# The front of the expert layers: token-major logits, a choice by pairwise comparison, and one-hot products for the first pair of experts

## Chip, core and metric

The kernel runs on one core of a Trainium2 chip. The metric is the time of one execution on the device in microseconds (us). TensorE is the matrix engine (PE in the rows, PEld its weight loads), VectorE is DVE, ScalarE is ACT, GpSimd is POOL, and SyncE (SP) issues most of the transfers.

## What is computed

One inference step of a small hybrid decoder: 256 prompt tokens and 8 sample tokens, 264 in all, model width 1024. Layer one mixes tokens with a gated MLP, layer two with block-sparse attention over a paged cache, and each is followed by a mixture of experts. The change touches the part of that mixture which decides where each token goes, and fetches the rows:

```python
def hier_moe(x, norm_g, w_rg, b_rg, w_re, b_re, w_gate, w_up, w_down):
    h = rms_norm(x, norm_g)
    lg = h @ w_rg + b_rg                       # 4 groups
    g_sel = argmax(lg); p_grp = max(softmax(lg))
    le = (h @ w_re + b_re).reshape(..., 4, 4)  # 4 experts in each group
    top_v, top_i = top_k(le[g_sel], 2)
    w_top = softmax(top_v) * p_grp
    for e in range(16):                        # gates: w_top at the two chosen experts, 0 elsewhere
        he = silu(h @ w_gate[e]) * (h @ w_up[e])
        y = y + gates[e] * (he @ w_down[e])
```

All data is float32. The three matrices of an expert have 2 MB each, so that one mixture of experts reads 100 MB of weights.

## The kernel before

The program is written out by hand for each engine, in five instruction streams that meet at semaphores; an engine carries out its own stream in order. Features lie on partitions (`xT`: 8 tiles of 128 features x 264 tokens) except where a step needs tokens on partitions.

**The mixer's end.** The output projection makes the 8 feature tiles one after the other on TensorE (L1047 in layer one, L1448 in layer two); VectorE adds each to `xT` (L1559, L1901), ScalarE squares it (L675) and makes `hT`, the row times the norm's gain (L677). Two tiles behind, TensorE runs `sum_and_route` for each: a product with a matrix of ones (L916) that sums the squares over features, with the sum on all 128 partitions, and one with the 20 router columns (L925).

**The expert front (`moe`, before its branch).** ScalarE takes the root of the sums (L679), VectorE the reciprocal `rstd` of 128x264 (L1491) and the logits times `rstd` (L1564); TensorE turns those to token-major (L1080) and VectorE adds the bias. Then VectorE chooses in a chain of small dependent operations on tokens x (3 token tiles x 4 or 16): three times `argmax` (L1582 to L1586), once for the group and twice for the experts, up to `chose` (L1605). Beside that GpSimd multiplies the 8 tiles of `hT` by `rstd` (L614), TensorE turns them to rows (24 turns, L1092), ScalarE copies the rows out of PSUM to `hr` (L718) and stores them to `h_rows` in HBM (L723). From `chose` TensorE counts each token's place within its expert (L1099 to L1102), VectorE makes the gates, the ranks and for each pair of experts a one-hot matrix `hot` of tokens x 128 slots (64 for each expert, L1632); `owners` (L1110) is a product of `hot` with token numbers and gates. GpSimd then clears a buffer (L620) and fetches the pair's 128 rows from `h_rows` with an indirect DMA (L623); `turn_rows` (L1118) turns them to feature-major in two PSUM banks, and ScalarE (L733) and VectorE (L1647) copy the halves to `hg`. `keep_clock` (L1059) are products of the identity that nobody reads.

**The pairs.** Eight pairs of experts follow in order. TensorE makes gate and up with the pair's two experts in the two column halves of its array (L1213, 64 instructions a pair), the previous pair's scatter (L1194), turns of the hidden rows (L1224), `owners` and `turn_rows` for pairs further on, and down (L1241). The weights go through a ring of 8 slots of 2 MB. SP issues their loads in a fixed order, each behind a wait for the product that frees its slots: gate and up of pair 0 long before, down of pair 0 and gate of pair 1 when the mixer's projection is through (L452), up and down of pair 1 in halves while pair 0's gate and up run (L471), gate of pair 2 after down of pair 0, up of pair 2 after up of pair 1, down of pair 2 after down of pair 1, and so on. Where a token count of an expert exceeds 64, another branch handles all tokens; the data here doesn't take it.

Of the kernel before, what the change touches and what calls it, by code (L numbers as in the profile page):

```python
# [25 lines left out]
P = 128  # L26
# [30 lines left out]
def const_layout():  # L57

    at, off = {}, 0
    for name, n in [("ident", P), ("ones", P), ("earlier", P), ("causal", 3 * P), ("iota", CAP),  # L60
                    ("cos", 3 * ROT), ("sin", 3 * ROT), ("pick", 2 * NBLK), ("sum4", NS), ("first", EPG), ("blk", NBLK), ("valid", 3), ("token", 3)]:
        at[name] = (off, n)
        off += n
# [3 lines left out]
def constants():  # L67
# [15 lines left out]
    put("iota", np.tile(np.arange(CAP), (P, 1)))  # L83
# [16 lines left out]
    put("first", np.tile(np.arange(EPG) - 9.0, (P, 1)))  # L100
# [37 lines left out]
def program(nc, a, o):  # L138

    ctx = ExitStack()  # L140
    with ctx:
# [24 lines left out]
        rms, rstd = roots[:, 0, :], roots[:, 1, :]  # L166
        mixed = roots
# [40 lines left out]
        gr = region(2112, 2, D)  # L208
# [20 lines left out]
        gm, pg, mn, m1, m2, e2, w1, w2 = (small(3) for _ in range(8))  # L229
        ohg, oh1, oh2, leg, le2, cand, ex = (small(3, 4) for _ in range(7))  # L230
        prod16 = small(3, 16)
# [50 lines left out]
        def rows_of(half):  # L282

            return dr[:, 4 * half:4 * half + 4, :], PB[4 + half][:, :].rearrange("q (k p) -> q k p", k=4)

# [91 lines left out]
        def pair_of(name):  # L377
            return [sem(f"{name}{l}") for l in L2]

        lgT_out, lgT_made, lg_out, hr_out, hr_kept = (sem(n) for n in ["lgT_out", "lgT_made", "lg_out", "hr_out", "hr_kept"])  # L380
# [4 lines left out]
            "soft_in", "soft_out", "chose_made", "rank_out", "many_set", "moe_done"])  # L385
        gate_out, up_out, down_out = (pair_of(n) for n in ["gate_out", "up_out", "down_out"])
# [181 lines left out]
        def _(pool):  # L568
# [41 lines left out]
            def moe(l):  # L610
                pool.wait_ge(rstd_made, 2 * l + 1)
                pool.dma_start(places, a["consts"][:, CN:CN + T]).then_inc(g_load, 16)
                for k in range(KT):
                    nc.gpsimd.tensor_tensor(hT[:, k, :], hT[:, k, :], rstd, ALU.mult).then_inc(h_made, 1)  # L614

                def gather(i, b):

                    if i >= 2:
                        pool.wait_ge(turned[l], 2 * i - 2)
                    nc.gpsimd.memset(gr[:, b, :], 0.0).then_inc(cleared, 1)  # L620
                    pool.wait_ge(cleared, 1 + l * NPAIR + i + 1)
                    pool.wait_ge(owner_made[l], i + 1)
                    pool.indirect_dma_start(gr[:, b, :], None, h_rows[l],  # L623
                                            bass.IndirectOffsetOnAxis(row_of[b][:, 0:1], 0),
                                            bounds_check=T - 1, oob_is_err=False).then_inc(gr_load[l][b], 16)
                pool.wait_ge(h_stored, 48 * (l + 1))
                gather(0, 0)
# [1304 lines left out]
```

## Time and profile before

| | us |
|---|---|
| median of 3 runs (lowest, highest) | 1044.71 (1041.49, 1046.93) |
| span of the profiled execution | 1044.4 |
| last addition of the mixer to the first expert product, layer one | 219.14 to 254.06 |
| the same, layer two | 775.17 to 806.11 |
| last expert product, layer one and layer two | about 485 and 1031 |

The page of the profile gives busy time by engine, the span in 40 slices (the granted TensorE clock and the share of busy DMA engines among them), and the chain of work that ended last. The timeline lists merged instructions in order of time: start, length, engine, line, operation, output and inputs, count, and in brackets how long the engine had been idle before and what ended that. The table of windows gives busy time of each engine in a stretch. A TensorE product in float32 stands as two instructions, a turn as one.

### The profile page before, as it was taken

How to read it: one execution, taken by the hardware profiler on the slowest of the kernel's cores; microseconds unless marked ns; L12 is line 12 of the kernel's file. 1: busy time of each engine (PE TensorE's matmuls, PEld its weight loads, DVE VectorE, ACT ScalarE, POOL GpSimd, SP SyncE). 2: the span in 40 equal slices, each digit the busy share in tenths (PEclk: the TensorE clock that was granted, in tenths of full speed). 3: DMA queues.
4: the chain of work that ended last, by engine and by line, in shares of the span. 5: the costliest groups of instructions: out<-in, count | busy, mean ns of one | idle time of the engine just before them, and what ended most of it. 6: DMA issues, size and time to landing. Idle time of an engine off the chain costs nothing.

```text
span 1044.4 us, 12585 instructions
## 1 busy us (share of the span) xinstructions
PE 940.2 (90%) x4275; PEld 530.7 (51%) x4275; DVE 397.8 (38%) x1828; ACT 159.0 (15%) x400; POOL 67.6 (6%) x93
## 2 busy tenths in 40 slices
PE   6999999986999989898999989766996999989897
PEld 5888888755444444334343434334665344434334
DVE  2144540042133322014787856887124133322014
ACT  2102010020000000002323220223322000000001
POOL 3000200021000000000000000000003000000000
PEclk9999999985999999999998999766997999999999
DMA  9903637054989999999768999998623989999991
GB/s 364 379 30 106 211 128 310 0 226 159 401 326 427 421 422 418 418 419 390 289 233 318 400 339 401 411 410 356 276 107 138 385 327 428 419 421 421 416 420 69
DMA packets 63071, 327.42 MB, mean 314 GB/s; under 512 B 6312, under 2 KB 6536, under 8 KB 52120
## 3 DMA queue, kind: packets, MB, share of 16 engines
q1 hardware_dynamic: 57392, 312.56, 74.6%
q0 software_dynamic: 4720, 11.77, 3.5%
q10 hardware_dynamic: 896, 2.30, 0.6%
q8 instruction: 34, 0.56, 0.2%
q14 instruction: 29, 0.24, 0.1%
HBM read 324.14 MB, written 6.52 MB: 317 GB/s over the span
## 4 chain that ended last, share of the span: by engine, by line
PE 76%; DVE 10%; DMA 6%; issue 5%; ACT 1%; SPq 1%; POOL 1%; ACTq 0%; DVEq 0%; POOLq 0%
PE bank L1213 20%; PE bank L993 11%; PE bank L1241 9%; PE bank L1297 7%; PE bank L1047 6%; DMA ring<-in_moe_w_gate 5%; DVE ring L1747 4%; PE bank L1194 4%; PE bank L1448 3%; PE bank L1412 2%; PE bank L1314 2%; DVE xT L1690 1%; PE bank L1118 1%; PE bank L988 1%; PE bank L1273 1%
## 5 line engine op out<-in xcount | busy, mean ns | idle before, releaser
L1213 PE MATMUL bank<-ring,arena 128*64 128x512 f32 x1024 | 235.6, 616 | 22.5 <-issue 20.7
L1213 PEld LDWEIGHTS bank<-ring,arena 128*64 128x64 f32 x1024 | 85.2, 142 | 170.0 <-issue 167.9
L993 PE MATMUL bank<-arena,ring 128*128 128x264 f32 x512 | 120.5, 393 | 0.1
L1241 PE MATMUL bank<-ring,arena 128*64 128x512 f32 x512 | 113.4, 595 | 2.0 <-ACT arena L754 2.0
L1747 DVE CUSTOM_DVE_ANT_0 ring<-ring,bank 128x128 f32<-128x128 f32 x512 | 110.9, 281 | 8.9 <-PE bank L1314 7.6
L993 PEld LDWEIGHTS bank<-arena,ring 128*128 128x128 f32 x512 | 96.8, 192 | 16.4
L1697 DVE TENSOR_TENSOR arena<-arena,bank 128x512 f32<-128x512 f32 x16 | 11.0, 688 | 246.3 <-PE bank L1213 246.3
L1297 PE MATMUL bank<-ring,arena 128*128 128x512 f32 x192 | 94.9, 645 | 1.2 <-ACT arena L862 1.2
L1241 PEld LDWEIGHTS bank<-ring,arena 128*64 128x64 f32 x512 | 36.2, 137 | 67.9 <-issue 65.5
L1194 PE MATMUL bank<-arena 128*128 128x264 f32 x256 | 63.4, 393 | 1.8 <-ACT arena L759 1.7
L1297 PEld LDWEIGHTS bank<-ring,arena 128*128 128x128 f32 x192 | 37.8, 205 | 53.5 <-issue 50.6
L1047 PE MATMUL bank<-arena,ring 128*128 128x264 f32 x256 | 58.6, 388 | 0.0
L1194 PEld LDWEIGHTS bank<-arena 128*128 128x128 f32 x256 | 46.8, 190 | 22.6 <-issue 11.4
L1690 DVE TENSOR_TENSOR xT<-xT,bank 128x264 f32<-128x264 f32 x128 | 54.7, 428 | 7.8 <-PE bank L1194 6.4
L1047 PEld LDWEIGHTS bank<-arena,ring 128*128 128x128 f32 x256 | 48.1, 190 | 10.1 <-DVE xT L1559 2.2
L1716 DVE COPY arena<-bank 128x512 f32<-128x512 f32 x16 | 11.1, 692 | 88.1 <-PE bank L1241 88.1
L1747 DVE DVE_READ_ACCUMULATOR2_ANT arena<- 128x1 f32 x512 | 41.6, 81 | 0.0
L754 ACT ACTIVATE arena<-bank 128x512 f32<-128x512 f32 x16 | 9.6, 597 | 191.7 <-PE bank L1224 191.7
L623 POOL DMA_INDIRECT arena<-h_rows,row_of x16 | 16.1, 1009 | 307.9 <-DVE arena L1643 305.5
L1412 PE MATMUL bank<-ring,arena 128*32 128x512 f32 x256 | 34.4, 686 | 0.0
L1448 PE MATMUL bank<-arena,ring 128*128 128x264 f32 x128 | 30.1, 391 | 0.5 <-issue 0.5
L1448 PEld LDWEIGHTS bank<-arena,ring 128*128 128x128 f32 x128 | 23.8, 190 | 6.6 <-DVE xT L1901 2.2
(245 smaller groups left out, 844.0 us busy)
## 6 DMA issues: line engine op xcount, KB each, us to landing
ring<-in_moe_w_gate SPq DMA_DIRECT2D x32, 2048.0 KB, 21.4
ring<-in_moe_w_up SPq DMA_DIRECT2D x28, 2048.0 KB, 18.4
ring<-in_moe_w_down SPq DMA_DIRECT2D x28, 2048.0 KB, 14.4
ring<-in_cache_k SPq DMA_DIRECT2D x64, 512.0 KB, 8.1
ring<-in_cache_v SPq DMA_DIRECT2D x64, 512.0 KB, 6.7
ring<-in_a_w_in SPq DMA_DIRECT2D x7, 2048.0 KB, 34.2
ring<-in_a_w_out SPq DMA_DIRECT2D x4, 2048.0 KB, 8.1
ring<-in_moe_w_up SPq DMA_DIRECT2D x8, 1024.0 KB, 6.8
```

What stands on the lines that cost most here:

```text
L623: pool.indirect_dma_start(gr[:, b, :], None, h_rows[l], bass.IndirectOffsetOnAxis(row_of[b][:, 0:1], 0), bounds_check=T - 1, oob_is_err=Fa ...
L993: return mm(bank[:, 0:T], slot(base + k // 2, 2)[:, k % 2, j * P:(j + 1) * P], hT[:, k, :], start=(k == 0), stop=(k == KT - 1))
L1047: last = mm(PB[j % 2][:, 0:T], slot(c // 4, 4)[:, c % 4, j * P:(j + 1) * P], vT[:, c, :], start=(c == 0), stop=(c == CT - 1))
L1194: last = mm(y_bank(i, j)[:, 0:T], dr[:, j, :], sT, start=True, stop=True)
L1213: last = mm(bank[64 * e:64 * e + 64, :], hg[:, int(odd), k, CAP * e:CAP * (e + 1)], slot(base + e, KT)[:, k, :], start=(k == 0), stop=(k = ...
L1241: last = mm(PB[4 + half][64 * e:64 * e + 64, :], heT[:, f, CAP * e:CAP * (e + 1)], slot(down[0] + e, FT)[:, f, 512 * half:512 * (half + 1) ...
L1297: last = mm(PB[u % 2][:, :], h[:, k, t * P:(t + 1) * P], slot(W_QKV[m][half], KT)[:, k, :], start=(k == 0), stop=(k == KT - 1))
L1314: mm(PB[6 + half][:, :], bc(ident[0:NS, s:s + 1], [NS, P]), q_s[0:NS, 512 * half:512 * (half + 1)], start=True, stop=True).then_inc(qb_out, 1)
L1412: last = mm(PB[4][32 * q:32 * q + 32, :], pe4[:, c, g, :], W[:, v_slot, (g % 4) * D + 512 * half:(g % 4) * D + 512 * (half + 1)], start=(g ...
L1448: last = mm(PB[j % 2][:, 0:T], slot(W_O[h // 4], 4)[:, h % 4, j * P:(j + 1) * P], aT[:, h, :], start=(h == 0), stop=(h == H - 1))
L1690: v.tensor_tensor(xT[:, j, :], xT[:, j, :], y_bank(i, j)[:, 0:T], ALU.add).then_inc(moe_done if isinstance(i, int) and i == NPAIR - 1 else ...
L1747: last = v.tensor_tensor_reduce(kb, kb, PB[6 + half][:, i * P:(i + 1) * P], 1.0, 0.0, ALU.mult, ALU.add, sc[:, c, g, h:h + 1])
```

## The change

Both expert fronts are rewritten; the pairs after the first keep their way.

- *Sums and routing.* `sum_and_route` makes only 32 copies of the sum, in columns 0 to 31 of the array, and the router's product in columns 32 to 51, into one bank. VectorE copies those 52 rows out without scaling, TensorE turns them, and root and reciprocal are taken token-major on 3 values a partition; the scaling joins the bias in one operation for each token tile.
- *Rows.* GpSimd no longer scales `hT`. TensorE turns the unscaled `hT` inside the mixer's loop (`turn_h`, the same 24 turns), the rows of a token tile in two banks, and ScalarE scales by `rstd` in its copies to `hr`.
- *Choice.* All 15 groups of four logits are compared pair by pair in three operations on 240 elements; the counts of lost comparisons give the group, the chosen two and the best. One exponential on 60 elements replaces two. The gates are made after the ranks.
- *First pair.* `first_rows` makes pair 0's feature-major rows directly: 24 products of `hr` with `hot`, in the place of its gather and turns. `owners(0, 0)` moves behind pair 0's up product. The gathers of the other pairs stay; the buffer is cleared once and not before each gather.
- `keep_clock` has 8 and 3 products in the place of 10 and 12.

```diff
             def sum_and_route(l, sq, k):
-                sum_square(2 * l, sq, k)
+                pe.wait_ge(sq_made, KT * 2 * l + k + 1)
+                mm(PB[2][0:32, 0:T], ones[:, 0:32], sq[:, k, :], ..., tile_position=(0, 0))
-                last = mm(PB[3][0:NGRP + NE, 0:T], wr[:, l, k, :], xT[:, k, :], ...)
+                last = mm(PB[2][32:32 + NGRP + NE, 0:T], wr[:, l, k, :], xT[:, k, :], ..., tile_position=(0, 32))
+            def turn_h(l, k):
+                pe.wait_ge(hx_made, HX + KT * l + k + 1)
+                for t, (t0, n) in enumerate(TILES):
+                    if t < 2 or k < KT // 2:
+                        tr(row_bank(t, k // 4)[0:n, (k % 4) * P:(k % 4 + 1) * P], hT[:, k, t0:t0 + n], ident)
+                if k == KT - 1:
+                    for i in range(KT // 2, KT):
+                        last = tr(row_bank(2, 1)[0:NS, (i % 4) * P:(i % 4 + 1) * P], hT[:, i, 2 * P:T], ident)
+                    last.then_inc(hr_out, 1)
...
             # TensorE, front
+                def first_rows():
+                    pe.wait_ge(hr_kept, 6 * l + 6)
+                    pe.wait_ge(hot_made[l], 1)
+                    for k in range(KT):
+                        for t, (t0, n) in enumerate(TILES):
+                            last = mm(PB[k // 4][:, (k % 4) * P:(k % 4 + 1) * P], hr[0:n, t, k * P:(k + 1) * P], hot[0:n, 0, t, :],
+                                      start=(t == 0), stop=(t == 2))
+                        if k % 4 == 3:
+                            last.then_inc(first_out, 1)
-                pe.wait_ge(hr_kept, 6 * l + 6)
-                owners(0, 0)
-                owners(1, 1)
-                keep_clock(12)
                 pe.wait_ge(many_set, l + 1)
                 flag = pe.value_load(many[P - 1:P, 0:1], min_val=0, max_val=T)
+                first_rows()
+                owners(1, 1)
...
             # ScalarE, front
-                        nc.scalar.activation(hr[...], PB[4 + i % 4][...], ACT.Copy)
+                        nc.scalar.activation(hr[...], row_bank(t, half)[...], ACT.Copy, scale=rstd_tok[0:n, t:t + 1])
...
             # VectorE, front
+                link(v.tensor_tensor(duel, bc(fours.unsqueeze(2), all44), bc(fours.unsqueeze(3), all44), ALU.subtract))
+                link(v.tensor_tensor(won, duel, bc(const("beats").unsqueeze(1), [P, 3 * 5, EPG * EPG]), ALU.is_ge))
+                link(v.tensor_reduce(lost, won, AX.X, ALU.add))
+                link(v.tensor_tensor(ohg, lost[:, :, 0:NGRP], bc(const("valid").unsqueeze(2), s34), ALU.is_lt))
+                v.scalar_tensor_tensor(out=in_groups(chose), in0=losses, scalar=2.0, in1=of_group(ohg),
+                                       op0=ALU.is_lt, op1=ALU.mult).then_inc(chose_made, 1)
...
             # GpSimd, front
-                for k in range(KT):
-                    nc.gpsimd.tensor_tensor(hT[:, k, :], hT[:, k, :], rstd, ALU.mult).then_inc(h_made, 1)
-                    if i >= 2:
-                        pool.wait_ge(turned[l], 2 * i - 2)
-                    nc.gpsimd.memset(gr[:, b, :], 0.0).then_inc(cleared, 1)
+                pool.wait_ge(hot_made[l], 1)
+                nc.gpsimd.memset(gr, 0.0).then_inc(cleared, 1)
                 pool.wait_ge(h_stored, 48 * (l + 1))
-                gather(0, 0)
                 gather(1, 1)
...
             # TensorE, pair 0
+                        else:
+                            owners(0, 0)
+                        if first:
+                            turn_rows(0, 1)
                         if not (isinstance(i, int) and i >= NPAIR - 2):
                             owners(i + 2, int(odd))
```

Where instructions stand, at two places. The first is TensorE in layer one's expert front, from the end of the mixer's sums to the end of the front. Before, with L1059 the identity products, L1080 the logits' turns, L1092 the rows' turns, L1099 to L1102 the counts and L1110 the owners:

```order
L1059 MATMUL bank<-consts 128x128 x10
L1080 MATMUL bank<-consts,arena 128x20 x2
L1080 MATMUL bank<-consts,arena 8x20
L1092 MATMUL bank<-consts,arena 128x128 x8
L1092 MATMUL bank<-consts,arena 8x128 x4
L1092 MATMUL bank<-consts,arena 128x128 x8
L1092 MATMUL bank<-consts,arena 8x128 x4
L1099 MATMUL bank<-arena,consts 128x48
L1100 MATMUL bank<-arena,consts 128x32
L1102 MATMUL bank<-arena,consts 128x16
L1110 MATMUL bank<-arena 128x3 x6
L1059 MATMUL bank<-consts 128x128 x12
```

After, with L950 and L953 the last of the rows' turns, L1109 the logits' turns, L1116 to L1119 the counts, L1089 the identity products, L1151 the read of the largest count for the branch, and L1128 the one-hot products:

```order
L950 MATMUL bank<-consts,arena 128x128 x4
L953 MATMUL bank<-consts,arena 8x128 x4
L1109 MATMUL bank<-consts,arena 128x52 x2
L1109 MATMUL bank<-consts,arena 8x52
L1089 MATMUL bank<-consts 128x128 x8
L1116 MATMUL bank<-arena,consts 128x48
L1117 MATMUL bank<-arena,consts 128x32
L1119 MATMUL bank<-arena,consts 128x16
L1089 MATMUL bank<-consts 128x128 x3
L1151 TENSOR_LOAD many
L1151 ISA x2
L1128 MATMUL bank<-arena 128x128 x24
```

Most of the rows' turns have moved up into the mixer's loop, the read of the count stands ahead of the one-hot products, and only one of the owners' products is left in the front, behind them.

The second place is VectorE in the same front, from the mixer's last addition on. Before, with L1491 the reciprocal, L1564 the scaled logits, L1570 and L1572 the bias and L1582 to L1588 the group's choice, which is the first third of the chain up to `chose`:

```order
L1491 RECIPROCAL roots<-roots 128x264
L1564 TENSOR_TENSOR arena<-bank,roots 20x264
L1566 COPY arena<-consts 128x6
L1567 MEMSET arena 128x60
L1570 TENSOR_TENSOR arena<-bank,rbias 128x40
L1572 TENSOR_TENSOR arena<-bank,rbias 8x20
L1582 TENSOR_REDUCE arena<-arena 128x3
L1583 TENSOR_TENSOR arena<-arena 128x12
L1584 TENSOR_TENSOR arena<-arena,consts 128x12
L1585 TENSOR_REDUCE arena<-arena 128x3
L1586 TENSOR_TENSOR arena<-arena 128x12
L1588 TENSOR_TENSOR arena<-arena 128x12
```

After, with L1606 the copy of sums and logits, L1611 the reciprocal, L1614 scale and bias, L1628 to L1631 the comparisons, L1632 the group and L1634 `chose`:

```order
L1606 COPY arena<-bank 52x264
L1607 COPY arena<-consts 128x6
L1608 MEMSET arena 128x60
L1611 RECIPROCAL rstd_tok<-rms_tok 128x3
L1614 SCALAR_TENSOR_TENSOR arena<-bank,rstd_tok,rbias 128x20 x2
L1614 SCALAR_TENSOR_TENSOR arena<-bank,rstd_tok,rbias 8x20
L1628 TENSOR_TENSOR arena<-arena 128x240
L1629 TENSOR_TENSOR arena<-arena,consts 128x240
L1631 TENSOR_REDUCE arena<-arena 128x60
L1632 TENSOR_TENSOR arena<-arena,consts 128x12
L1634 SCALAR_TENSOR_TENSOR arena<-arena 128x48
L1638 TENSOR_REDUCE arena<-arena 128x3
```

The wide reciprocal is gone, and `chose` stands 10 instructions behind the copy; before, `chose` (L1605) stood 28 instructions behind the reciprocal.

## Rows read from the trace of the kernel before

**Rows 1.** Timeline, layer one, mixer's last addition to the first expert product

```profile
219.14 0.43 DVE L1559 TENSOR_TENSOR xT<-xT,bank 128x264 f32<-128x264 f32 x1 [7.89 <-PE bank L1047]
...
221.98 0.48 ACT L679 ACTIVATE roots<-bank,eps 128x264 f32<-128x264 f32 x1 [1.54 <-PE bank L916]
...
225.24 5.64 POOL L614 TENSOR_TENSOR arena<-arena,roots 128x264 f32<-128x264 f32 x8
...
225.81 5.10 DVE L1583 TENSOR_TENSOR arena<-arena 128x12 f32<-128x12 f32 x1
...
228.49 1.72 ACT L718 ACTIVATE arena<-bank 128x512 f32<-128x512 f32 x3 [4.52 <-PE bank L1092]
...
234.56 0.53 ACTq L723 DMA_DIRECT2D h_rows<-arena  x1
...
235.40 0.21 DVE L1605 TENSOR_TENSOR arena<-arena,consts 128x48 f32<-128x48 f32 x1
...
245.77 0.95 POOL L620 MEMSET arena<- 128x1024 f32 x1 [14.89 <-DMA h_rows<-arena]
...
254.06 8.23 PE L1213 MATMUL bank<-ring,arena 128*64 128x512 f32 x24 [0.83 <-issue]
```

**Rows 2.** Timeline, layer two, the same stretch

```profile
775.17 0.43 DVE L1901 TENSOR_TENSOR xT<-xT,bank 128x264 f32<-128x264 f32 x1 [4.33 <-PE bank L1448]
...
791.41 0.21 DVE L1605 TENSOR_TENSOR arena<-arena,consts 128x48 f32<-128x48 f32 x1
...
804.19 1.09 PE L1118 MATMUL bank<-consts,arena 128*128 128x128 f32 x8 [1.10 <-issue]
```

**Rows 3.** Chain that ended last: start us, us, what; gate and up of pair 0

```profile
254.06 16.83 PE bank L1213 x64
...
803.09 1.10 issue
806.11 13.97 PE bank L1213 x64
```

**Rows 4.** Windows: busy us (count) of PE, PEld, DVE, ACT, POOL; PEclk, DMA share, GB/s

```profile
227.00:231.00 4.00, 2.83 (x15) 1.69 (x15) 3.96 (x2) 1.67 (x3) 3.88 (x6) 0.74 1.03 415
255.00:259.00 4.00, 4.00 (x12) 2.22 (x10) 0.00 (x0) 0.00 (x0) 0.00 (x0) 0.50 0.02 4
259.00:263.00 4.00, 4.00 (x20) 2.41 (x18) 0.00 (x0) 0.00 (x0) 0.00 (x0) 0.92 0.36 76
788.00:792.00 4.00, 0.47 (x4) 0.33 (x2) 3.26 (x19) 2.55 (x6) 0.00 (x0) 0.59 0.64 262
```

**Rows 5.** Timeline of SP's issues, expert weights

```profile
260.61 4.24 SPq L471 DMA_DIRECT2D ring<-in_moe_w_up  x4
...
307.89 0.94 SPq L452 DMA_DIRECT2D ring<-in_moe_w_down  x2
...
857.09 0.94 SPq L452 DMA_DIRECT2D ring<-in_moe_w_down  x2
```

**Rows 6.** Timeline, the mixer's loop in layer one, two feature tiles

```profile
203.40 7.39 PE L1047 MATMUL bank<-arena,ring 128*128 128x264 f32 x32
...
211.72 7.39 PE L1047 MATMUL bank<-arena,ring 128*128 128x264 f32 x32
```

**Rows 7.** Timeline, rows whose durations price the new operations

```profile
222.42 2.50 PE L1059 MATMUL bank<-consts 128*128 128x128 f32 x20
...
231.89 0.23 DVE L1591 TENSOR_TENSOR arena<-arena 128x48 f32<-128x48 f32 x1 [0.16 <-DVE arena L1588]
...
235.66 0.66 PE L1099 MATMUL bank<-arena,consts 128*128 128x48 f32 x2 [2.55 <-DVE arena L1605]
...
238.35 0.55 DVE L1632 TENSOR_TENSOR arena<-consts,arena 128x384 f32<-128x384 f32 x1
...
242.14 4.76 PE L1059 MATMUL bank<-consts 128*128 128x128 f32 x24
```

**Rows 8.** DMA issues: KB each, median us to landing

```profile
arena<-h_rows,row_of POOLq DMA_INDIRECT x16, 9.3
```

More of the change, by code:

```diff
@@ L82, in constants @@
     put("causal", np.concatenate([m, np.zeros((P, P)), m], 1))
-    put("iota", np.tile(np.arange(CAP), (P, 1)))
+    put("iota", np.tile(np.arange(CAP) + 1.0, (P, 1)))
     half = ROT // 2
@@ L99, in constants @@
     put("pick", s)
-    put("first", np.tile(np.arange(EPG) - 9.0, (P, 1)))
+    j = np.arange(EPG)
+    least = np.where(j[None, :] < j[:, None], 0.0, np.where(j[None, :] > j[:, None], np.finfo(np.float32).tiny, 3e38))
+    put("beats", np.tile(least.reshape(1, EPG * EPG), (P, 1)))
     put("blk", np.tile(np.arange(NBLK) + 1.0, (P, 1)))
@@ L228, in small @@
             return region(ro - n, *shape)
-        gm, pg, mn, m1, m2, e2, w1, w2 = (small(3) for _ in range(8))
-        ohg, oh1, oh2, leg, le2, cand, ex = (small(3, 4) for _ in range(7))
-        prod16 = small(3, 16)
+        gm, pg, m1, share = (small(3) for _ in range(4))
+        ohg = small(3, 4)
+        best, e20, lost = small(3, 16), small(3, NGRP + NE), small(3, NGRP + NE)
         gates = small(3, 16)
@@ L1211, in pair @@
                             for k in range(KT):
+                                if first and k == KT // 2:
+                                    pe.wait_ge(first_hi, FIRST_HG + l + 1)
                                 for e in range(2):
@@ new lines, in moe @@
+                dve.wait_ge(rstd_made, 2 * l + 1)
+                for t, (_, n) in enumerate(TILES):
+                    ran(v.scalar_tensor_tensor(out=lg[0:n, t, :], in0=PB[2][0:n, t * by_token + 32:t * by_token + 32 + NGRP + NE],
+                                               scalar=rstd_tok[0:n, t:t + 1], in1=bias[0:n], op0=ALU.mult, op1=ALU.add))
+                settle()
+                lgg, lge = lg[:, :, 0:NGRP], lg[:, :, NGRP:]
+                lge44 = lge.rearrange("p t (g j) -> p t g j", g=4)
@@ L1627, in onehot, with slots_of @@
-                def onehot(i, b):
-                    if not (isinstance(i, int) and i < 2):
-                        dve.wait_ge(owner_out[l], i - 1)
-                    v.tensor_copy(marks[:, b, :, 0:2], gates[:, :, bass.ds(2 * i, 2)])
+                def slots_of(i, b):
                     v.tensor_tensor(hot[:, b, :, :].rearrange("p t (e s) -> p t e s", e=2),
@@ L1707, in pair @@
                         last.then_inc(sT_made[l], 1)
+                        if known and i == 0:
+                            onehot(2, 0)
+                            copy_hg(1, 1)
                         if not (known and i >= NPAIR - 2):
                             dve.wait_ge(sT_made[l], i + 1)
-                            owner_rows(i + 2, b, n + 1)
-                        if not (known and i == NPAIR - 1):
+                            owner_rows(i + 2, b, n + b)
+                        if not (known and i in (0, NPAIR - 1)):
                             copy_hg(i + 1, 1 - b)
```

256 lines of the change are left out of this document (130 added, 126 removed).

## The prediction

> **What bounds the kernel now.** I read the timeline of both expert fronts first, then the chain, the granted clock, and SP's queue. In layer one 34.9 us pass from the start of the mixer's last addition (219.14) to the first expert product (254.06) [rows 1]; in layer two 30.9 us (775.17 to 806.11) [rows 2, 3]. In neither is an engine full: the two stretches are one serial path over ACT, DVE, PE, POOL and a gather. Three pieces stand out. VectorE's second small operation of the group choice takes 5.10 us where its likes take about 0.2, and it starts and ends with GpSimd's 5.64 us of row scaling [rows 1]: so long as GpSimd works, VectorE doesn't get on. From `chose` (235.61) to the first product are 18.4 us, most of it store, gather, turn, copy; in layer two 14.5 [rows 1, 2, 3]. And pair 0's gate and up take 16.83 us in layer one but 13.97 in layer two [rows 3], because the granted clock is 0.50 until past 259, 1.2 of 2.4 GHz, and then 0.92 [rows 4].
>
> Does an earlier start of pair 0 come through? The later pairs are bound by weights, but SP issues them behind PE's progress. In layer one DMA is at 0.02 of its capacity in 255 to 259 [rows 4], since the ring is full until pair 0 has read half its gate weights (issue at 260.61). Down of pair 2, issued at 307.89, waits for down of pair 1, that is for PE; from 254.06 that is 53.8 us, in layer two 51.0 (806.11 to 857.09) [rows 1, 3, 5], the difference being the slow clock. Behind that issue the queue stays full, so the end follows it. Hence an earlier pair 0 counts in full until the DMA engines have no gap left ahead of that issue. Weights from about 220 on that have to move before it: six loads of 4.2 MB and 2 MB of rows, 27 MB at 415 GB/s [rows 4], 66 us, so not before some 285 to 286: at most about 22 us of the 307.89 can go in layer one. In layer two down of pair 0 has landed already, the limit is wider.
>
> **The change part by part**, for one front, each against the profiled execution.
>
> *Loop and sums.* A feature tile returns after 8.32 us, of which its 16 products take 7.39 [rows 6], so sums and routing cost 0.93 each. In two column strips they may overlap as gate and up do: 64 instructions of 512 columns take 13.97 us [rows 3], 0.22 each, so 264 columns 0.11, and four of them 0.45; I take 0.5. The upper end is no overlap, 0.93 to 1.2. The 24 turns cost 1.09/8 = 0.14 each [rows 2]. Ahead of the last addition stand 5 sums with routing (minus 2.1) and 14 turns (plus 1.9): minus 0.2. From the last addition to the sum's end were 2.84 us (219.14 to 221.98) [rows 1]; now three times 0.5 and two turns, 1.8: minus 1.0. The last square is made while the sums of the two tiles ahead of it run.
>
> *Choice.* From the sum's end (221.98) to `chose` (235.40 + 0.21) are 13.6 us [rows 1]. Now: the last 8 turns 1.1, which hide VectorE's copy of the logits; three logits turns 0.4; two roots 0.45; reciprocal 0.25; three scalings 0.5; three operations on 240 elements; group and `chose` 0.45. VectorE took 0.23 us for 48 elements and 0.55 for 384 [rows 7]; on that line 240 take 0.41, with the hand-over 0.44, together 1.3. Sum 4.4, a gain of 9.2, of which 4.9 is the wait for GpSimd. All 0.2 us steps are read from the neighbours of the row at 231.89. The bounds are 240-element operations at twice the price (plus 1.3) and the roots hidden (minus 0.4). GpSimd's single clearing, twice the 0.95 us of the old one [rows 1], starts behind `hot`, where VectorE waits for the exponential anyway.
>
> *Rows to the first product.* The counts take 1.4 us (three times the 0.66 at the slow clock, overlapping [rows 7]); the seven operations for the exponential run beside them; then largest count, ranks and `hot` with hand-overs, 1.1: `hot` is there 2.5 us after `chose`. PE's read of the count, with its branch 1.10 us before [rows 3], lies in that wait. ScalarE's six scaled copies at 1.72/3 = 0.57 us [rows 1] follow the reciprocal, 3.4 us, and end a good microsecond ahead of `hot`; the three stores and two table loads come behind them, and `hot` of pair 1 is later than that of pair 0 by some 4 us, less than the products last. `first_rows` is 24 products of 128x128 by 128 columns: the same shape took 2.50 us for 10 (20 instructions) at the full clock and 4.76 for 12 at 0.5 [rows 7], 0.25 and 0.40 each: 6.0 us, at the worst 9.5. I take 6.0, because PE would be idle for only about 2 of the 7 us ahead of it. Owners of pair 1 and the branch: 1.1. Sum 9.6, against 18.4 and 14.5: minus 8.8 in layer one, minus 4.9 in layer two. The halves' copies to `hg` lie behind the second half of the products and the owners.
>
> *Clock in pair 0.* With PE busy before it, layer one gets back 16.83 - 13.97 = 2.9; layer two has nothing to get.
>
> *Pair 0's inside.* `owners(0, 0)` costs 0.7 while PE waited for VectorE's product there: nothing. But the gather for pair 1 comes nearer. In layer one the last store was issued at 234.56 and all had landed only at 245.77, as weights held the DMA engines [rows 1]; now (1.8 + 2.2 + 3.4 and the issues behind 219) they are issued by 228 and land, at the same 11 us, near 239. The gather then takes its 9.3 us [rows 8], to 249; PE asks for it 15.5 us into pair 0, near 250. That is thin: I take 1 us, between 0 and 6. The Trainium skill says in "DMA: Bandwidth & Descriptors", section on queues, rings and completion order, that each DMA engine goes round its queues packet by packet. By that rule the stores would not have to let the weights pass, and this term would be 0; the landing at 245.77, just behind the last weights, doesn't decide it.
>
> *Sum.* Layer one: 0.2 + 1.0 + 9.2 + 8.8 + 2.9 - 1 = 21.1, just inside the limit of 22. Layer two: 0.2 + 1.0 + 9.2 + 4.9 = 15.3. Together 36.4: the span goes from 1044.4 to 1008.0. The median of the runs is 0.3 above that span; I forecast **1008 us**.
>
> **The rivals.** *The strips don't overlap.* For it: sum and route are two short products between full-width ones, not a long run like gate and up. Then each costs 0.93 to 1.2: the loop grows by 1.9 to 3.2 in place of shrinking by 0.2, and the tail by 0.2 to 1.0 in place of shrinking by 1.0, which makes 3.3 to 5.4 a front: 1015 to 1019, about 1017. The Trainium skill, "TensorEngine Tiling (Array Packing)", Tiling Modes, Key Properties, says that a change of tiling mode drains the array. The change makes two of them for each feature tile, so by that rule this rival, or part of it, is what happens. Against it: the 0.93 of before is no more than four streams one after the other (7.39/32 = 0.23 each [rows 6]), so overlap has half a microsecond to give even if a change of mode takes part of it.
>
> *The clock falls in the front.* Before, it fell to 0.5 in both, when PE was busy 2.8 of 4 us or less [rows 4]. The new front has waits too: about 1 us ahead of the counts, 1 ahead of the one-hot products. Then the products take 9.5 in place of 6.0, and pair 0 starts slow, up to 2.9 [rows 3, 4]: 3.5 to 6.4 a front. In one front 1013, in both about 1019.
>
> *The gather is the new wait* in layer one: plus 5 beyond the forecast, 1013.
>
> *Slower than before.* The clock stays at 0.5 from the front through the first pairs. Two pairs of 51 us would then take 102, and as down of pair 2 is issued behind them, the loss goes straight to the end. The gain of about 18 a front is eaten up when the slow clock lasts 36 us; through both pairs in both fronts it would be about 1110. Against it: in layer one the clock rose after some 5 us of pair 0's products [rows 4].
>
> *The front is not the bound.* If weights set the time from the front on, the end wouldn't move: 1044 to 1048 with the turns in the loop. The gap of DMA at 255 to 259 [rows 4] speaks against it.
>
> **How the numbers follow.** Chances: forecast, within 4 us, 0.50; clock in one or both fronts 0.22; strips 0.14; gather 0.08; a bit faster than the forecast (turns or chain cheaper) 0.03; slower than before 0.015; no change 0.015. The range 1001 to 1021 takes in the first four with their bounds and leaves out combinations of two of them. Half a percent, 5 us, is about what a measurement of this kernel can tell from no change; faster by more than that has 0.96, within it 0.02, slower 0.02.
>
> **What would show it.** From the start of the last addition to `chose` about 6.2 us in both fronts (16.5 before), no VectorE operation of 5 us; `first_rows` of 6 us at clock 1.0; first expert product about 15.8 us after the start of the last addition; gate and up of pair 0 at 14 us in both layers; in layer one hardly a gap in DMA between 220 and down of pair 2. A feature tile with its three turns at about 8.3 us is the forecast, 8.7 and more the rival of the strips. The prediction is wrong if the one-hot products run at the slow clock, if PE waits for the gather in pair 0, or if down of pair 2 isn't earlier by what pair 0 is.

## The result, and the profile after

The changed kernel takes 1028.22 us (median of 4 runs, 1026.02 to 1029.50) against 1044.01 us (also 4 runs, the three told of ahead among them); the ratio is 0.985, with a 95% interval of 0.983 to 0.987. It is faster, as forecast, but by 16 us and not by 36: 1028 lies above the range of 1001 to 1021. The profiled execution has a span of 1024.2 us, 20.2 less than that of before.

The timeline of the changed kernel, layer one, from the mixer's last addition on (start us, us, engine, line, operation; in brackets the idle time before and what ended it). It answers to [rows 1]:

```profile
216.40 0.43 DVE L1601 TENSOR_TENSOR xT<-xT,bank 128x264 f32<-128x264 f32 x1 [7.62 <-PE bank L1074]
...
218.42 0.42 DVE L1606 COPY arena<-bank 52x264 f32<-52x264 f32 x1 [1.60 <-PE bank L940]
...
220.37 3.52 ACT L731 ACTIVATE arena<-bank,rstd_tok 128x512 f32<-128x512 f32 x6 [0.31 <-DVE rstd_tok L1611]
...
220.92 0.41 DVE L1628 TENSOR_TENSOR arena<-arena 128x240 f32<-128x240 f32 x1
...
222.45 0.21 DVE L1634 SCALAR_TENSOR_TENSOR arena<-arena 128x48 f32<-128x48 f32 x1
...
224.50 0.56 DVE L1654 TENSOR_TENSOR arena<-consts,arena 128x384 f32<-128x384 f32 x1
...
225.37 13.19 PE L1128 MATMUL bank<-arena 128*128 128x128 f32 x48 [1.05 <-DVE arena L1654]
...
238.49 1.44 PE L1139 MATMUL bank<-arena 128*128 128x3 f32 x6
...
241.08 15.77 PE L1248 MATMUL bank<-ring,arena 128*64 128x512 f32 x64 [1.15 <-issue]
```

Down to `hot` (L1654, made at 225.06) everything stands where the forecast had it: `chose` (L1634) 6.26 us after the start of the last addition, `hot` 2.4 us later, no operation of 5 us. Then come the 24 one-hot products of `first_rows` (L1128, two instructions each): 13.19 us in place of 6.0. In layer two, the answer to [rows 2], they take longer still, and gate and up of pair 0 (L1248) is slow too:

```profile
767.24 15.03 PE L1128 MATMUL bank<-arena 128*128 128x128 f32 x48 [0.89 <-DVE arena L1654]
782.20 1.44 PE L1139 MATMUL bank<-arena 128*128 128x3 f32 x6
783.57 15.88 PE L1248 MATMUL bank<-ring,arena 128*64 128x512 f32 x64
```

The windows of the changed kernel (window, its length, PE busy and count, granted clock, DMA share, GB/s) show the clock, as [rows 4] did before; the first three are layer one, the last four layer two:

```profile
226.00:228.00 2.00, 2.00 (x12) 0.93 0.94 276
...
236.00:238.00 2.00, 2.00 (x7) 0.50 0.96 406
...
244.00:246.00 2.00, 2.00 (x10) 0.81 0.03 8
...
766.00:768.00 2.00, 1.11 (x7) 0.75 1.00 416
768.00:770.00 2.00, 2.00 (x9) 0.50 1.24 336
...
784.00:786.00 2.00, 2.00 (x6) 0.50 0.01 4
786.00:788.00 2.00, 2.00 (x8) 0.63 0.57 148
```

It falls to 0.50 (1.2 of 2.4 GHz) before 228 in layer one and at 767 in layer two. By the shares of these windows it comes back only at about 244.8 and 787.5, though PE is busy through the products all that time. SP's issues of down of pair 2, the answer to [rows 5], show what reached the later pairs:

```profile
294.33 0.93 SPq L464 DMA_DIRECT2D ring<-in_moe_w_down  x2
...
836.93 0.94 SPq L464 DMA_DIRECT2D ring<-in_moe_w_down  x2
```

They stand 77.9 and 78.5 us behind the start of the last addition, before 88.8 and 81.9: minus 10.8 and minus 3.4. Last addition to the end of gate and up shrank by 11.3 (51.7 to 40.4) and 3.9 (44.9 to 41.0). So an earlier pair 0 does go through to the later pairs; it is only much less early than forecast (21.9 and 15.1).

One price can be read here already. The weight loads of the products in layer two (PEld, two loads for each product):

```profile
769.08 0.93 PEld L1128 LDWEIGHTS bank<-arena 128*128 128x128 f32 x4 [0.22 <-issue]
770.23 0.50 PEld L1128 LDWEIGHTS bank<-arena 8*128 8x128 f32 x2 [0.22 <-issue]
770.96 0.93 PEld L1128 LDWEIGHTS bank<-arena 128*128 128x128 f32 x4 [0.22 <-issue]
```

Four loads with 128 rows, a hole of 0.22, two loads with 8 rows (the tile of the 8 sample tokens), a hole of 0.22, and so on: 1.87 us for three products, 0.63 each. The busy products of [rows 7], equal in shape but without such changes, take 0.40 at this clock. No instruction accounts for the holes.

### The profile page after: what moved, and what is told of

Same layout as the page of the kernel before. It is cut to its first block, busy times and chain, and to the rows that moved or that the text cites. A ratio compares the mean times of both kernels' runs of the same rounds, so it can differ in the third digit from the quotient of the medians.

```text
span 1024.2 us, 12582 instructions
## 1 busy us (share of the span) xinstructions
PE 935.6 (91%) x4311; PEld 528.4 (52%) x4311; DVE 372.0 (36%) x1797; ACT 158.6 (15%) x400; POOL 42.4 (4%) x61
## 4 chain that ended last, share of the span: by engine, by line
PE 76%; DVE 10%; DMA 8%; issue 3%; SPq 2%; ACT 1%; ACTq 0%; DVEq 0%
PE bank L1248 18%; PE bank L1020 11%; PE bank L1280 9%; DMA ring<-in_moe_w_gate 7%; PE bank L1335 7%; PE bank L1074 6%; DVE ring L1788 4%; PE bank L1224 4%; PE bank L1486 3%; PE bank L1128 3%; PE bank L1450 2%; PE bank L1352 2%; SPq L464 1%; DVE xT L1728 1%; PE bank L1311 1%
## 5 line engine op out<-in xcount | busy, mean ns | idle before, releaser
L1248 PE MATMUL bank<-ring,arena 128*64 128x512 f32 x1024 | 230.4, 605 | 25.9 <-issue 24.0
L1248 PEld LDWEIGHTS bank<-ring,arena 128*64 128x64 f32 x1024 | 80.2, 140 | 173.1 <-issue 172.0
L1280 PE MATMUL bank<-ring,arena 128*64 128x512 f32 x512 | 113.4, 595 | 2.1 <-ACT arena L769 2.1
L1020 PEld LDWEIGHTS bank<-arena,ring 128*128 128x128 f32 x512 | 95.7, 190 | 15.9
L1280 PEld LDWEIGHTS bank<-ring,arena 128*64 128x64 f32 x512 | 36.2, 137 | 67.7 <-issue 66.5
L1074 PEld LDWEIGHTS bank<-arena,ring 128*128 128x128 f32 x256 | 48.2, 190 | 8.0
L769 ACT ACTIVATE arena<-bank 128x512 f32<-128x512 f32 x16 | 9.6, 597 | 188.3 <-PE bank L1261 188.3
L1128 PE MATMUL bank<-arena 128*128 128x128 f32 (+1 forms) x96 | 28.2, 449 | 1.9 <-DVE arena L1654 1.9
L767 ACT ACTIVATE arena<-bank 128x512 f32<-128x512 f32 x16 | 9.6, 597 | 126.8 <-PE bank L1248 126.8
## 6 DMA issues: line engine op xcount, KB each, us to landing
ring<-in_moe_w_up SPq DMA_DIRECT2D x28, 2048.0 KB, 18.4
ring<-in_moe_w_down SPq DMA_DIRECT2D x28, 2048.0 KB, 15.2
```

The source lines that it names most:

```text
L1020: return mm(bank[:, 0:T], slot(base + k // 2, 2)[:, k % 2, j * P:(j + 1) * P], hT[:, k, :], start=(k == 0), stop=(k == KT - 1))
L1074: last = mm(PB[j % 2][:, 0:T], slot(c // 4, 4)[:, c % 4, j * P:(j + 1) * P], vT[:, c, :], start=(c == 0), stop=(c == CT - 1))
L1128: last = mm(PB[k // 4][:, (k % 4) * P:(k % 4 + 1) * P], hr[0:n, t, k * P:(k + 1) * P], hot[0:n, 0, t, :], start=(t == 0), stop=(t == 2))
L1248: last = mm(bank[64 * e:64 * e + 64, :], hg[:, int(odd), k, CAP * e:CAP * (e + 1)], slot(base + e, KT)[:, k, :], start=(k == 0), stop=(k = ...
L1280: last = mm(PB[4 + half][64 * e:64 * e + 64, :], heT[:, f, CAP * e:CAP * (e + 1)], slot(down[0] + e, FT)[:, f, 512 * half:512 * (half + 1) ...
```

## The experiments

Two pairs of theories to begin with. **A**: the clock falls because PE waits in two places ahead of the products, 1.1 us ahead of the counts and 1.05 ahead of `first_rows`; against it **B**, the products don't hold the clock, whatever stands ahead. **C**: the change between 8 and 128 rows of weights costs time; against it **D**, weights that change with every product are slow however many rows they have. The "busy products" are those of `keep_clock`, whose results nobody reads.

All kernels compute the whole reference. This table holds the timeline's readings of each profile, layer one / layer two, in us; "wait ahead" is PE's idle time just ahead of the first expert product, and "front" is from the start of the last addition to that product:

```
kernel                          first_rows    wait ahead    front          gate and up    median
changed kernel                  13.19/15.03   1.15/none     24.68/25.15    15.77/15.88    1028.22
fill (more busy products)        8.48/ 8.48   3.09/0.92     21.31/18.97    15.43/15.39    1018.57
pad (128 rows everywhere)        5.60/ 7.03   5.38/1.67     20.54/18.07    15.76/15.65    1016.48
group (8-row products last)      6.17/ 7.53   3.97/1.15     19.88/18.25    16.37/15.65    1019.97, one run
fillpad                          5.60/ 5.60   4.50/3.37     19.63/18.35    16.95/15.45    1018.67
fall (branch turned round)      13.30/14.97   none          23.59/25.07    16.25/16.06    1028.52
fillfall                         8.48/ 8.48   none          18.17/18.01    13.95/13.95    1014.37
padfall                          5.60/ 7.22   none          15.10/16.52    13.95/13.95    1011.11
fillpadfall                      5.59/ 5.59   none          15.10/14.93    13.95/13.95    1012.70
ahead_counts                     8.48/13.24   3.85/none     22.06/23.36    16.77/16.32    1025.27, one run
ahead_rows                       8.48/ 8.48   3.45/1.08     21.67/19.14    15.58/15.33    1017.10, one run
```

Read the columns of the fronts rather than spans: the attention between the layers (layer one's last down issue to layer two's last addition) took anything from 312.1 to 321.6 us in these profiles.

### More busy products (fill)

```diff
-                keep_clock(8)
+                keep_clock(12)
...
-                keep_clock(3)
+                keep_clock(6)
```

> The changed kernel with more of the products that only keep TensorE busy: 12 in place of 8 between the logits' turns and the counts, 6 in place of 3 between the counts and the one-hot products. Theory A, the clock falls because TensorE waits some 1 us in two places ahead of the one-hot products: the granted clock stays 1.0 through them, a group of three takes 1.05 us as it did in layer one before the fall, so they take 8.4 us in place of 13.19 and 15.03, owners 0.8 in place of 1.44, and gate and up of pair 0 take 14.0 in place of 15.8; span 1024.2 - 4.8 - 6.6 - 3.7 - 1.2 = about 1008. Rival B, the clock falls whatever stands ahead, because the one-hot products themselves do not hold it: 13 to 15 us again, span 1022 to 1026.

Ratio to before 0.976 (0.974 to 0.979). A holds, B falls: the clock stays at 1.0 through the products, which take 8.48 us in both layers. But the front gains less than the products in layer one, and gate and up is still slow. The timeline of this kernel, both layers:

```profile
227.36 8.48 PE L1128 MATMUL bank<-arena 128*128 128x128 f32 x48 [0.38 <-DVE arena L1654]
235.78 0.83 PE L1139 MATMUL bank<-arena 128*128 128x3 f32 x6
239.70 15.43 PE L1248 MATMUL bank<-ring,arena 128*64 128x512 f32 x64 [3.09 <-issue]
...
762.09 8.48 PE L1128 MATMUL bank<-arena 128*128 128x128 f32 x48 [0.22 <-DVE arena L1654]
...
772.25 15.39 PE L1248 MATMUL bank<-ring,arena 128*64 128x512 f32 x64 [0.92 <-issue]
```

A new wait stands ahead of the first expert product, 3.09 us "for issue", that is for nothing the profile names. During it the clock falls (at about 239.3 and 771.8), so that pair 0 starts slow.

### The same number of rows everywhere (pad), or fewer changes (group)

For `pad`, GpSimd clears rows 8 to 127 of the sample tokens' tile, and all products read 128 rows:

```diff
+                nc.gpsimd.memset(hr[:, 2, :], 0.0).then_inc(hr_clear, 1)
...
+                act.wait_ge(hr_clear, l + 1)
...
-   last = mm(..., hr[0:n, t, k * P:(k + 1) * P], hot[0:n, 0, t, :],
+   last = mm(..., hr[:, t, k * P:(k + 1) * P], hot[:, 0, t, :],
```

> The changed kernel with the third product of each group (8 tokens) given 128 rows of weights, rows 8 to 127 cleared by GpSimd ahead of it; number and order of the products stay. Theory C, the change between weights of 8 and of 128 rows costs 0.22 us each time at clock 0.5, where the weight loads show that idle time: gone, so 24 products of 0.465 (four loads in 0.93) take 11.2 us in place of 15.03 in layer two and about 10 in place of 13.19 in layer one; span about 1017. Rival D, the loads are slow because every product has new weights, however many rows: 15.0 and 13.2 again, span 1024. If the clearing holds VectorE up as the row scaling did before, about 0.9 us more per front.

Ratio 0.975 (0.972 to 0.978). For `group` only the order within a half is another (the start and stop flags go with it):

```diff
-                    for k in range(KT):
-                        for t, (t0, n) in enumerate(TILES):
+                    for half in range(2):
+                        for tiles in ((0, 1), (2,)):
+                            for k in range(4 * half, 4 * half + 4):
+                                for t in tiles:
...
```

> The changed kernel with the one-hot products of each half in another order: the eight of 128 tokens first, then the four of 8 tokens, so that the number of rows changes 4 times in place of 16. Theory C: 12 changes of 0.22 less, 2.7 us a front, first_rows 10.5 and 12.3. Rival D: 13.2 and 15.0 again.

C holds, D falls, and by more than expected. In `group` the 8-row products are all still there, only next to each other, so it is the change that costs and not the short product:

```profile
227.69 6.17 PE L1131 MATMUL bank<-arena 128*128 128x128 f32 x48 [1.06 <-DVE arena L1657]
...
766.31 7.53 PE L1131 MATMUL bank<-arena 128*128 128x128 f32 x48 [0.89 <-DVE arena L1657]
```

The weight loads of `pad` in layer one, now one unbroken row of 48:

```profile
227.26 5.43 PEld L1130 LDWEIGHTS bank<-arena 128*128 128x128 f32 x48 [1.25 <-issue]
```

At the full clock 24 products take 8.48 us with 16 changes of row count (fill), 6.17 with 4 (group), 5.60 with none (pad): (8.48 - 5.60) / 16 = 0.18 us a change. And with the changes the low clock lasts longer. In layer two `pad` starts its products (at 765.16) at 0.50 as the changed kernel does, but has 1.0 back some 3 us later:

```profile
764.00:766.00 2.00, 1.11 (x7) 0.69 1.04 437
766.00:768.00 2.00, 2.00 (x11) 0.50 1.07 299
768.00:770.00 2.00, 2.00 (x19) 0.96 0.82 283
```

The changed kernel stayed at 0.50 from 767 to 787. In layer one `pad` and `group` kept 1.0 through the products, with the waits ahead of them unchanged. So in layer one, in these profiles, the fall took both, the waits ahead and the products with changes. In layer two the waits alone were followed by a fall, and the changes made it last. What stands in the records is the same "busy"; why the clock came back under one kind and not under the other, no run here shows.

The Trainium skill, "TensorEngine Tiling (Array Packing)", Tiling Modes, Key Properties, says that a change of tiling mode drains the array. Holes of 0.22 us at exactly these places agree with it. The page counts tiles of 32 and of 128 rows as different modes; that the 8-row weights ran as a 32-row tile is what one would conclude, not what a row shows.

### Both (fillpad)

> Both edits, more busy products and padded weights. If A and C both hold: 24 products at 0.21 to 0.23 are 5.0 to 5.5 us at clock 1.0 in both fronts, the first expert product 16 us after the start of the last addition in place of 24.7 and 25.2, gate and up of pair 0 at 14.0, span about 1002. If only A holds: about 1008. If only C holds: about 1017.

Ratio 0.975 (0.971 to 0.979), no better than either edit alone: the products are down to 5.60 us in both layers, the front stays at 19.6 and 18.4. The gain has turned into the new wait:

```profile
231.18 0.73 PE L1141 MATMUL bank<-arena 128*128 128x3 f32 x6
236.41 16.95 PE L1250 MATMUL bank<-ring,arena 128*64 128x512 f32 x64 [4.50 <-issue]
...
775.32 15.45 PE L1250 MATMUL bank<-ring,arena 128*64 128x512 f32 x64 [3.37 <-issue]
```

Between owners and the first expert product PE branches: the path for all tokens stands directly behind the branch, the path for pairs, which is taken, behind that. The DMA view has queues of their own for instructions. In this kernel's window 233 to 234 it reads (packets, MB, time as a share of 16 engines):

```profile
q1 hardware_dynamic: 20, 0.33, 76.4%
q10 hardware_dynamic: 22, 0.08, 19.1%
q8 instruction: 1, 0.02, 5.5%
```

One packet of 16,384 bytes on q8. By the trace's packet records it starts at 233.83 and lasts 0.89, and the first expert product starts 1.69 us after its end. In all twelve fronts with that order of the branch and a wait behind owners (changed kernel and ahead_counts in layer one; fill, pad, group, fillpad and ahead_rows in both; the last two kernels are told of below) the first expert product starts 1.56 to 1.85 us after the end of the last such packet, while owners end anywhere from 0.9 to 5.4 us ahead of it. That gave theory **E**: PE waits for the code at the branch's target (that the block holds this code is not in the record of the packet). Against it **F**: it waits for gate weights, or for the copies of the first rows.

### The branch turned round (fall, fillfall, fillpadfall)

The condition is inverted, and the two paths change places; the path for pairs then follows the branch directly:

```diff
-                with pe.If(flag > LIMIT):
+                with pe.If(flag < LIMIT + 1):
+                    def scatter(i):
...
                 with pe.Else():
+                    pe.wait_ge(h_stored, 48 * (l + 1))
...
-                    def scatter(i):
```

> The changed kernel with TensorE's branch turned round: the path for pairs, which is taken, follows the branch directly, and the path for all tokens stands behind it. Nothing else is changed. Theory E, between owners and the first expert product TensorE waits for the code of the branch's target (a block of 16 KB on the instruction queue): the wait of 1.15 us in layer one goes, to 0.3 or less, layer two had none; span 1023 to 1024. Rival F, it waits for gate weights or for the copies of the first rows: nothing changes.

Ratio 0.984 (0.980 to 0.988): alone it moves nothing that the times can tell, as expected, since the slow products hide the load; the wait of 1.15 us in layer one is gone.

> More busy products (12 and 6) and the branch turned round, third products with 8 rows as they are. Theory E: the wait ahead of the first expert product, 3.09 us in layer one and 0.92 in layer two with the busy products alone, falls below 0.4 in both, the clock has no cause left to fall, and gate and up of pair 0 take 14.0 in place of 15.4; the one-hot products take 8.5. First expert product 18.5 us after the start of the last addition in both layers; span 1008, plus or minus 3. Rival F: 21.3 and 19.0 after it and span 1014 to 1017 as with the busy products alone.

> More busy products, padded weights and the branch turned round. Theory E: the waits of 4.50 and 3.37 us go, one-hot products of 5.6 us end where the first expert product starts 1 us later, that is 16 us after the start of the last addition (19.6 and 18.4 with the branch as it was), gate and up of pair 0 at 14.0; span about 1004 to 1008. Rival F: 19.6 and 18.4 as before, span 1014 to 1018. If the gather is next in layer one, TensorE shows idle time ahead of the turns of pair 1's rows.

Ratios 0.973 (0.970 to 0.977) and 0.972 (0.969 to 0.975). E holds, F falls: with the same weights and copies the wait is gone in all four fronts, and gate and up takes 13.95, since no wait lets the clock fall. Against the versions with the branch as it was the medians are 4 us lower with 8-row products (1018.57 to 1014.37) and 6 us with padded ones (1018.67 to 1012.70), but the intervals of the ratios overlap: it is the fronts that show the gain, and the times only point the same way. The timeline of `fillpadfall`:

```profile
225.56 5.59 PE L1130 MATMUL bank<-arena 128*128 128x128 f32 x48 [0.42 <-DVE arena L1656]
230.99 0.73 PE L1141 MATMUL bank<-arena 128*128 128x3 f32 x6
231.65 13.95 PE L1192 MATMUL bank<-ring,arena 128*64 128x512 f32 x64
245.53 0.83 PE L1141 MATMUL bank<-arena 128*128 128x3 f32 x6
...
249.34 1.97 PE L1149 MATMUL bank<-consts,arena 128*128 128x128 f32 x8 [2.22 <-DMA arena<-h_rows,row_of]
251.10 1.28 PE L1141 MATMUL bank<-arena 128*128 128x3 f32 x6
...
770.23 13.95 PE L1192 MATMUL bank<-ring,arena 128*64 128x512 f32 x64
```

The fifth row shows what is next in layer one: the turns of pair 1's rows (L1149) wait for the gather, and the clock falls again. The windows of the same kernel:

```profile
246.00:248.00 2.00, 1.02 (x8) 1.00 1.01 418
248.00:250.00 2.00, 0.66 (x3) 0.69 1.01 422
250.00:252.00 2.00, 2.00 (x12) 0.50 1.01 424
```

And GpSimd's row, which says why: the gather could go out only when the rows were stored.

```profile
241.45 1.05 POOL L632 DMA_INDIRECT arena<-h_rows,row_of  x1 [14.38 <-DMA h_rows<-arena]
```

So down of pair 2 comes 17.3 us sooner after the last addition than in the kernel before, and not 22.7, which is what the front and pair 0 gained; in layer two, where the gather is in time, it is 15.5 of 16.0.

### Which of the two waits lets the clock fall (ahead_counts, ahead_rows)

`fill` with one of its two edits each: 12 and 3 busy products, or 8 and 6.

> The changed kernel with 12 in place of 8 busy products between the logits' turns and the counts, and 3 as before between the counts and the one-hot products. Theory A says that waits ahead of the products let the clock fall; if it is the first of the two (1.1 us ahead of the counts), the clock stays at 1.0 and the one-hot products take 8.5 us in both layers; if it is the second (1.1 us ahead of the products), 13 to 15 us again; if the two add up, something between, such as a fall in layer two alone.

> The changed kernel with 8 busy products ahead of the counts as before, and 6 in place of 3 between the counts and the one-hot products. If the second wait decides, 8.5 us in both layers at clock 1.0; if the first, 13 to 15 us again.

The wait just ahead of the products decides, as far as one profile of each tells: closing it holds the clock in both layers; closing the other holds it in layer one alone. In layer two of `ahead_counts`:

```profile
766.03 13.24 PE L1128 MATMUL bank<-arena 128*128 128x128 f32 x48 [0.89 <-DVE arena L1654]
```

A wait of 0.9 to 1.1 us there doesn't drop the clock every time, then. What decides between the two fronts stays open.

### Without the busy products (padfall)

> Padded weights and the branch turned round, busy products as in the changed kernel (8 and 3). One-hot products as with the padding alone, 5.6 us in layer one and 7.0 in layer two where the clock is low for their first 3 us, no wait ahead of the first expert product, gate and up of pair 0 at 14.0 in both; against the version with more busy products 1.4 us more in layer two, which the times cannot tell apart: span 1008 to 1013. In layer one TensorE waits 2 to 3 us for the gather of pair 1, as there.

Ratio 0.973 (0.968 to 0.977), the same as `fillpadfall`. Once the products all have 128 rows, more busy products are worth 1.6 us in layer two's front and nothing that the times can tell. In layer one this kernel waits for the gather as long as `fillpadfall` does, but its clock stays at 1.0:

```profile
249.00 1.09 PE L1149 MATMUL bank<-consts,arena 128*128 128x128 f32 x8 [2.18 <-DMA arena<-h_rows,row_of]
```

Down of pair 2 then comes 20.3 us sooner after the last addition than in the kernel before, in place of 17.3. Every run of either is faster than every run of both kernels of the case; I would keep this one, with the smaller edit.

## Why the prediction was wrong

**What was right.** The bound: an earlier pair 0 went through to the later pairs nearly in full. The loop: a feature tile returns after 8.16 us (8.3 forecast), of which the 16 products take 7.29, so sums and routing in two strips cost some 0.45 beside the three turns. The rival of the strips is out. These are the rows of one such tile, the answer to [rows 6]:

```profile
200.18 0.43 DVE L1601 TENSOR_TENSOR xT<-xT,bank 128x264 f32<-128x264 f32 x1 [7.73 <-PE bank L1074]
...
201.02 7.29 PE L1074 MATMUL bank<-arena,ring 128*128 128x264 f32 x32
...
208.34 0.43 DVE L1601 TENSOR_TENSOR xT<-xT,bank 128x264 f32<-128x264 f32 x1 [7.73 <-PE bank L1074]
```

The tail: last addition to the sum's end 2.0 (forecast 1.8). The choice: from there to `chose` 4.2 (4.4), with the 240-element operations at 0.41 as priced. `hot`: 2.4 behind `chose` (2.5). ScalarE's six copies: 3.52 (3.4). In the changed kernel the gather was no new wait, but only because the front was late: with the front at the forecast's 15.1 us the stores landed at 241.45 (forecast 239), the gather near 249 (249), and PE lost, in `fillpadfall`, 2.2 us of waiting and 3.0 of slow clock behind it (turns 1.97 for 1.04, owners 1.28 for 0.83, down 8.69 for 7.09). With the 2.2 of `padfall`, whose clock held, that spans 2.2 to 5.2: inside the 0 to 6 of the term, but not the 1 I took.

**What failed, by size.** From the last addition to the end of gate and up the forecast had 15.8 + 14.0 = 29.8 us; measured are 40.4 and 41.0.

- *The price of a one-hot product* failed first. I priced it from the busy products of [rows 7], 0.25 at the full clock and 0.40 at the low one, "at the worst 9.5". Those rows have one shape of weights throughout; `first_rows` changes between 128 and 8 rows sixteen times. At the full clock that makes 8.48 in place of 6.0. Without the changes it is 5.60, so the price for the shape was right, and the change of row count, a term that I put at nothing, is what was left out. I had the rule about modes in hand and looked for it at the strips alone.
- *The clock.* The rival was named, with a chance of 0.22 and a price of 3.5 to 6.4 a front. It happened in both, at 13.19 - 8.48 = 4.7 and 15.03 - 8.48 = 6.5 for the products, 0.6 for owners (1.44 in place of 0.83) and 1.8 and 1.9 for gate and up: 7.1 and 9.0, above that price. It is not independent of the first term either: `pad`, with the waits as they were, took the products to 5.60 and 7.03. The reason I gave against it, that PE would be idle for only about 2 of the 7 us ahead, was a true count (1.11 and 1.05 us) and no protection. The rise some 5 us into products [rows 4], which I held against a long fall, was that of pair 0's products; with the one-hot products it took 17 and 20 us, and came only when pair 0's had begun.
- *The branch.* I put PE's read of the count, "with its branch 1.10 us", of [rows 2, 3] into the wait ahead of `hot`, as if the change had moved it there. The count is read there, but the branch stays behind owners, and its price is not fixed: it is whatever is left of a code load. In the kernel before, the load in layer two ended, by the packet records, 1.56 us ahead of the turns that followed the branch [rows 2], so the row I read was this wait. In the sum it had what "owners of pair 1 and the branch: 1.1" left over, some 0.3. It costs 1.15 in layer one of the changed kernel, none in layer two, and 0.9 to 5.4 where the products are fast.

The first two make 2.5 + 7.1 = 9.6 in layer one and 2.5 + 9.0 = 11.5 in layer two; with the branch and steps of 0.1 to 0.2 that is the shortfall of 10.6 and 11.2. The two fronts with gate and up of pair 0 gained 15.2 us in place of 37.0; the profiled span gained 20.2, 5.0 more, mostly because the stages ahead of the two last additions were 4.4 us shorter in this execution (216.40 against 219.14, and 318.0 against 319.6 between the layers), of which the loop explains part and the spread of the attention the rest. The median, with 15.8, is near the fronts' own gain.

**Was the design wrong, or its surroundings?** With the row counts equal and the branch turned round, the front takes 15.1 and 14.9 us and gate and up 13.95, where the forecast had 15.8 and 14.0. The schedule was there to be had; the change met two costs of TensorE that no row of the kernel before showed apart, and one that a row showed and I misplaced. Even so the time is 1011 to 1013 and not 1008. In layer one the gather ends last, at the 2.2 to 5.2 us told above; the rest is within what the attention between the layers varies by.

**The limit by DMA.** I had put the earliest issue of down of pair 2 in layer one at some 285 to 286. The faster versions have it at 284.67, 286.06 and 287.99, with the DMA share between 0.97 and 1.09 in every window of 4 us from 228 to 272 in fillfall and fillpadfall. That agrees with the estimate; no run shows it as the bound by itself, since the gather acts at the same place.

## What to carry to other kernels

Price a new product from rows that change their weights' shape as it does: a short tile between full ones cost 0.18 us at each change here, and clearing the tile up to 128 rows, off the path, gave it back. Put the path that is taken directly behind a branch that stands on the critical path, because the old wait that hid the load of its code goes with the very edit that makes the path fast. And when a clock hangs on what an engine did before, forecast the stretch at both levels to its end, products, what follows and the first large stage, and give the slow one a chance that covers having seen such falls in the kernel before.

## What the hardware showed

- In these traces being busy was not enough to bring the clock back: with products that change between 128 and 8 rows TensorE stayed at 0.50 to their end, for 11 and 15 us, busy in every microsecond of them; with products of 128 rows the clock was back some 3 us after they began (pad, layer two).
- Where the taken path stood behind the other one, TensorE's first expert product started 1.56 to 1.85 us after the end of a block of 16,384 bytes on an instruction queue, in all twelve fronts with a wait there; with the taken path directly behind the branch that wait was absent in 8 of 8 fronts. The Trainium skill, "Runtime: NRT & Kernel Launch", Instruction fetch mechanics, says that a taken branch whose target is not among the pages already loaded forces a fetch before the program goes on, and gives the block as 16 KiB; the runs agree with both.
- Two busy queues got about as many packets each, not as many bytes: in the rows of fillpad above, 20 packets of weights stand beside 22 of the rows' stores, but 0.33 MB beside 0.08. In fillpadfall the 1.1 MB of stores, issued from 224.07 on, show a first packet at 228.4 and had landed only at 241.45; what the first 4 us of that are, no run shows. The Trainium skill, "DMA: Bandwidth & Descriptors", Queues, rings and completion order, says that an engine goes round its queues a packet at a time, which agrees with 20 beside 22. I had drawn from it that the stores would not have to wait for the weights; with smaller packets they got the smaller share.
